# HGRN2 heads of a recurrent decoder trunk: projections at the head of each stream, chunk matmuls four to a PSUM bank

## The chip, the cores and the metric

The kernel runs on one Trainium2 chip (trn2), on all 8 of its cores. Each core takes one prompt sequence of 2048 positions and 16 of the 128 samples, with the same weights; nothing passes between cores. The metric is the device time of the slowest core, in microseconds (us).

## What is computed

Two layers act on the prompt group and on the sample group: layer 0 holds an RG-LRU branch and a Mamba-2 branch, layer 1 is HGRN2 with 16 heads of 128 key and 128 value dimensions. The change touches layer 1 alone. Cut to that, the reference is:

```
u = rmsnorm(h, norm_w) @ w_in
q, fx, v, gate = jnp.split(u, [HK_C, 2 * HK_C, 2 * HK_C + D_C], axis=-1)
g = jnp.logaddexp(jnp.log(lb), jnp.log1p(-lb) + jax.nn.log_sigmoid(fx))
k = (1.0 - lb) * jax.nn.sigmoid(-fx)
...
S_new = jnp.exp(b_last)[..., None] * S + jnp.einsum('bhisk,bhisv->bhkv', k_dec, vs)
...
o = o * lax.rsqrt(jnp.mean(o * o, axis=-1, keepdims=True) + EPS)
o = o.reshape(Bsz, L, D_C) * c_norm_w.astype(F32) * jax.nn.silu(gate.astype(F32))
h = h + o.astype(h.dtype) @ w_out
```

For every head the scan makes, chunk by chunk, the outputs o from the decayed state S (inter-chunk) and from the masked scores of the chunk itself (intra-chunk), where b is the running sum of g inside a chunk. The sample group does one such step for each of its 128 states.

## The kernel before, in words

A core goes through its prompt in two passes of 1024 columns (`TH`). The first pass carries the 16 sample columns along (1040 columns, `has_s`), the second does not. Activations lie feature-major: 128 features on the partitions, columns along the free dimension. In a pass `layer1` (line 807) works in four blocks of four heads (line 927). A block loads four weight tiles of 1024x512 (value, query, forget, gate) through a pool of five buffers, makes the value projection `vtm` for the block's four heads (64 matmuls of 128x512, lines 932 to 936), and then runs the four heads as generators, `head_gen` (line 833). After the second and the fourth block an output projection adds `mixT` to the residual (lines 938 to 941).

`run_streams` (line 301) sets the order of the work. At most two generators are in flight; the second starts once the first has taken `skew` steps, and in each round every active generator takes one step, the older first. A step is the code between two `yield`s. Each engine then executes its share of what was emitted in that order. `SKEW_H` is 8 (line 23). Two sets of buffers (`sets`, line 816) alternate between heads, with names that begin with `c_`.

A head takes these steps: (1) forget projection, evacuated by Sigmoid into `c_sg`; (2) Ln into `c_g`, then on VectorE 1 - forget and the running sum `c_B` (lines 846 to 850); (3) chunk-wise centering of the sum, written back to `c_g`, and three small vectors of differences (853 to 861); (4) exponentials `c_sce` and `c_B`; (5) query projection, evacuated by a VectorE product with `c_B` into `c_qt` (867 to 873); (6) exponential of -g and the key product `c_kt`; (7, 8) for each of eight chunks of 128 columns a score matmul, masked into `c_At`, and a transposition of the keys, copied to `c_ktm` (878 to 888); (9) key-value matmuls copied to `c_kv`; (10) the state update, three VectorE instructions a chunk, which leave a bf16 copy `c_Sbf` of each chunk's starting state (894 to 898); (11, 12) two matmuls a chunk for the output, copied to `c_g` (900 to 907); in the first pass the sample step (`hgrn_samples`, line 949); (14) Square, then for each tile of up to 512 columns a matmul with `onesF` and Ln, which sums over the partitions (911 to 915); (15) Exp and the norm product; (16) gate projection, Silu, and the product into `mixT` (921 to 924). Each chunk's scores, transposed keys, key-value product and output occupy a PSUM bank of their own, 128 columns wide; `bank()` (line 195) hands out the eight banks in turn. `proj_fm` (line 342) makes a projection: 8 matmuls into one bank for every tile of columns, then the evacuation.

The helpers `act`, `acopy`, `tt`, `ts`, `stt`, `mm` and `tp` (lines 165 to 189) emit one instruction each, so in the profile most instructions carry the line of a helper: L166 is any ScalarE activation, L169 a ScalarE copy, L186 a matmul, L189 a transposition. ACT_TABLE_LOAD rows are not in the code; they stand where ScalarE's function changes to one whose table is not loaded.

## Time and profile before

| what | us |
|---|---|
| median of 3 runs (3825.65 to 3925.19) | 3826.31 |
| the profiled execution | 3825.58 |
| its span, first to last instruction of the slowest core (core 1) | 3824.4 |
| spans of the eight cores | 3799.0 to 3824.4 |
| TensorE busy (matmuls), of the span | 2216.4 |
| VectorE busy | 1623.8 |
| ScalarE busy | 1415.8 |

All eight cores do the same work and end within 0.7% of each other, so one core's trace stands for all. Busy times are sums over the whole span; a stage may have another limit than the whole. A row of a timeline gives start, duration, engine, line, operation, output <- inputs and count, and in brackets how long the engine was idle before it and what ended that.

### The profile page before, as it was taken

Reading aid. Unit: us, or ns where it says so; the run is one execution under the profiler, and the core shown is the slowest. Engines: PE = TensorE matmul, PEld = TensorE weight load, DVE = VectorE, ACT = ScalarE, POOL = GpSimd, SP = SyncE. Lnnn points to the kernel's source line nnn. Section 1 sums busy time; section 2 is a strip of 40 time slices with the busy share of each in tenths; the row PEclk is TensorE's granted clock in tenths of the full one; section 3 lists DMA queues with packets and bytes.
Section 4 is the critical chain, followed back from the end, with each engine's and each line's share of the span. In section 5 each row is a group of like instructions: output and inputs, shape, how many; then the busy total and the mean of one; then the engine's idle time right before and its main releaser. Section 6 shows DMA issues by size and latency. Waiting matters only on the chain.

```text
span 3824.4 us, 37961 instructions; the slowest of 8 cores (3799.0 to 3824.4 us)
## 1 busy us (share of the span) xinstructions
PE 2216.4 (58%) x10574; PEld 1119.5 (29%) x10574; DVE 1623.8 (42%) x3367; ACT 1415.8 (37%) x2676; POOL 79.4 (2%) x99
## 2 busy tenths in 40 slices
PE   3558565215755655755656745665657565755674
PEld 2223232102323333333323332232223222322232
DVE  1333535554344445345353333334343445354533
ACT  1673454101232323223332327544433445354421
POOL 0000000000000000000000000000000000000000
PEclk9768786557966766866766877886868777877786
DMA  6013020334521312312203321220114030403111
GB/s 116 11 23 45 11 33 1 77 96 86 74 48 48 63 44 48 63 44 56 55 23 65 63 89 22 33 34 11 17 22 56 11 45 1 66 1 44 17 23 64
DMA packets 165106, 167.51 MB, mean 44 GB/s; under 512 B 6515, under 2 KB 147071, under 8 KB 164582
## 3 DMA queue, kind: packets, MB, share of 16 engines
q0 software_dynamic: 89488, 88.64, 16.6%
q1 hardware_dynamic: 75414, 76.44, 6.7%
q8 instruction: 93, 1.52, 0.2%
q14 instruction: 111, 0.91, 0.1%
HBM read 218.23 MB, written 35.80 MB: 66 GB/s over the span
## 4 chain that ended last, share of the span: by engine, by line
PE 44%; DVE 24%; ACT 15%; issue 9%; DMA 7%; DVEq 1%; ACTq 0%; SPq 0%; POOL 0%; POOLq 0%
PE pb L186 41%; ACT L166 4%; ACT c_sg L166 3%; PE pb L189 3%; DVE hs_S L183 2%; DVE c_B L848 2%; DMA s_S<-sbs 2%; DVE Sc L183 1%; DVE mixT L175 1%; DVE s_S L183 1%; DVE c_Sbf L179 1%; DVE ytmp L175 1%; DMA xin<-xp 1%; DVE Sc L179 1%; DVE Wt L175 1%
## 5 line engine op out<-in xcount | busy, mean ns | idle before, releaser
L186 PE MATMUL pb<-xnT,wb 128*128 128x512 bf16 (+1 forms) x3680 | 820.1, 380 | 59.8 <-DVE dgA L179 24.1
L186 PEld LDWEIGHTS pb<-xnT,wb 128*128 128x128 bf16 x3680 | 348.4, 107 | 537.3 <-issue 285.9
L166 ACT ACT_TABLE_LOAD x257 | 329.7, 1283 | 455.9 <-PE pb L186 296.4
L186 PE MATMUL pb<-mixT,wb 128*128 128x512 bf16 (+1 forms) x1280 | 242.7, 350 | 36.9 <-DVE mixT L175 33.4
L186 PE MATMUL pb<-c_sg,onesF 128*128 128x512 f32 x160 | 123.4, 865 | 181.6 <-ACT c_sg L166 181.6
L186 PE MATMUL pb<-wb,xnT 128*128 128x512 bf16 (+1 forms) x816 | 205.6, 412 | 26.2 <-DVE xnT L183 26.2
L166 ACT ACTIVATE c_sg<-pb 128x512 f32<-128x512 f32 (+1 forms) x240 | 123.4, 514 | 214.2 <-PE pb L186 168.8
L186 PE MATMUL pb<-c_qsc,hs_S 128*128 128x16 f32 x512 | 111.7, 374 | 102.8 <-DVE hs_S L183 102.8
L175 DVE TENSOR_TENSOR hT<-hT,pb 128x512 f32<-128x512 f32 x160 | 93.5, 584 | 155.6 <-PE pb L186 151.1
L186 PEld LDWEIGHTS pb<-mixT,wb 128*128 128x128 bf16 x1280 | 109.6, 100 | 169.3 <-issue 68.4
L183 DVE SCALAR_TENSOR_TENSOR c_qt<-pb,c_B 128x512 bf16<-128x512 f32 x64 | 44.3, 692 | 233.6 <-PE pb L186 221.7
L186 PEld LDWEIGHTS pb<-c_qsc,hs_S 128*128 128x128 f32 x512 | 110.4, 332 | 106.6 <-issue 106.6
L166 ACT ACTIVATE c_sg<-c_g 128x1040 f32<-128x1040 f32 (+1 forms) x32 | 33.8, 1056 | 289.0 <-DVE c_g L973 288.4
L186 PE MATMUL pb<-c_qt,c_kt 128*128 128x128 bf16 x256 | 52.3, 247 | 145.3 <-DVE c_kt L175 116.1
L186 PE MATMUL pb<-Rm,mgt 128*128 128x512 f32 x128 | 108.2, 995 | 44.3 <-DVE Rm L175 44.3
L186 PEld LDWEIGHTS pb<-wb,xnT 128*128 128x128 bf16 (+1 forms) x816 | 85.2, 105 | 140.9 <-issue 63.2
L189 PE MATMUL pb<-identB,ynb 128*128 128x128 bf16 x128 | 18.7, 301 | 178.6 <-DVE ynb L179 167.5
L186 PE MATMUL pb<-sq,onesF 128*128 128x512 f32 (+1 forms) x240 | 99.1, 574 | 18.5 <-ACT sq L166 18.5
L186 PE MATMUL pb<-c_qt,c_Sbf 128*128 128x128 bf16 x256 | 49.6, 231 | 103.7 <-DVE c_Sbf L179 103.4
L186 PEld LDWEIGHTS pb<-c_sg,onesF 128*128 128x128 f32 x160 | 35.2, 275 | 246.7 <-issue 246.7
L183 DVE SCALAR_TENSOR_TENSOR hs_S<-hs_S,hs_eg,pb 128x128 f32<-128x128 f32 x256 | 88.9, 347 | 43.7 <-PE pb L186 15.0
L183 DVE SCALAR_TENSOR_TENSOR Sc<-c_kv,c_sce,Sc 128x128 f32<-128x128 f32 x256 | 90.0, 352 | 28.0 <-DVE Sc L179 1.0
(247 smaller groups left out, 3457.7 us busy)
## 6 DMA issues: line engine op xcount, KB each, us to landing
wb<-c_w_in POOLq DMA_DIRECT2D x36, 1024.0 KB, 11.3
wb<-ab_w_in POOLq DMA_DIRECT2D x22, 1024.0 KB, 11.0
...
```

Of the source, the lines that this page charges most:

```text
L166: return C.op("act", lambda: S_.activation(out=out, in_=in_, func=func, **kw), R, W)
L175: return C.op("dve", lambda: V.tensor_tensor(out=out, in0=in0, in1=in1, op=op), R, W)
L179: return C.op("dve", lambda: V.tensor_scalar(out=out, in0=in0, scalar1=s1, scalar2=None, op0=op0), R, W)
L183: return C.op("dve", lambda: V.scalar_tensor_tensor(out=out, in0=in0, scalar=scalar, in1=in1, op0=op0, op1=op1), R, W)
L186: return C.op("pe", lambda: nc.tensor.matmul(out, lhsT=lhsT, rhs=rhs, start=start, stop=stop), R, W, inc=True)
L189: return C.op("pe", lambda: nc.tensor.transpose(out, in_, ident), R, W, inc=True)
L848: C.op("dve", lambda: V.tensor_tensor_scan(out=Bc.ap[:, 0:TH], data0=onesF.ap[:, 0:1].to_broadcast([128, TH]), data1=gg.ap[:, 0:TH], initi ...
```

## The change

The steps of a head are cut anew. The query and gate projections move to steps 2 and 3, right behind the forget projection. Since the factors they are to be multiplied with don't exist yet, the query is evacuated raw in bf16 (`c_qraw`, two ScalarE casts) and multiplied later in one 1024-wide VectorE product, and the gate is evacuated by Silu into `c_sgate` (bf16) and multiplied at the end in one product over all columns. The eight chunks are done in two halves of `HC` = 4. In each half four score matmuls share one PSUM bank, as do four transpositions, four key-value matmuls and four outputs, and each bank is evacuated by one 512-wide instruction; `c_At`, `c_ktm`, `c_kv` and `c_Sbf` hold four chunks instead of eight. A head then has 18 steps (projections 1 to 3, scan and exponentials 4 to 7, first half 8 to 11, second half 12 to 15, sample step, norm, last products), and `SKEW_H` is 4 instead of 8. Core of the diff:

```diff
-SKEW_H = int(_os.environ.get("K_SKEW_H", "8"))
+SKEW_H = int(_os.environ.get("K_SKEW_H", "4"))
...
                     proj_fm(wf[0], wf[1], fc, xnT.ap, xnT.b, ncols, ev_f)
+                    yield
+
+                    def ev_q(pb, pbb, t0, tn):
+                        if t0 < TH:
+                            acopy(qraw.ap[:, t0:t0 + tn], pb[:, 0:tn], [pbb], [qraw.b])
+                        else:
+                            C.op("act", lambda: S_.mul(out=qsc.ap[:, 0:tn], in_=pb[:, 0:tn], mul=qscale), [pbb], [qsc.b])
+                    proj_fm(wq[0], wq[1], fc, xnT.ap, xnT.b, ncols, ev_q)
+                    yield
+
+                    def ev_g(pb, pbb, t0, tn):
+                        act(sgate.ap[:, t0:t0 + tn], pb[:, 0:tn], AF.Silu, [pbb], [sgate.b])
+                    proj_fm(wg[0], wg[1], fc, xnT.ap, xnT.b, ncols, ev_g)
                     yield
                     act(gg.ap[:, 0:n], sg.ap[:, 0:n], AF.Ln, [sg.b, dv.b], [gg.b], scale=omc, bias=lbc)
...
                     act(Bc.ap[:, 0:TH], gg.ap[:, 0:TH], AF.Exp, [gg.b], [Bc.b])
-                    yield
...
-                    proj_fm(wq[0], wq[1], fc, xnT.ap, xnT.b, ncols, ev_q)
+                    stt(qt.ap[:, 0:TH], qraw.ap[:, 0:TH], qscale, Bc.ap[:, 0:TH], ALU.mult, ALU.mult, [qraw.b, Bc.b], [qt.b])
...
-                    for j in range(NCH):
+                    for hf in range(NCH // HC):
+                        c0 = hf * HC * 128
                         pa, pab = bank()
+                        for jj in range(HC):
+                            cs = slice(c0 + jj * 128, c0 + (jj + 1) * 128)
+                            mm(pa[:, jj * 128:(jj + 1) * 128], kt.ap[:, cs], qt.ap[:, cs], True, True, [kt.b, qt.b], [pab], True)
+                        tt(AtA.ap[:], pa[:, 0:HC * 128].rearrange("p (j t) -> p j t", t=128), mle.ap[:].unsqueeze(1).to_broadcast([128, HC, 128]),
+                           ALU.mult, [pab, mle.b], [AtA.b])
...
+                        acopy(ktmA.ap[:], pkv[:, 0:HC * 128].rearrange("p (j t) -> p j t", t=128), [pkb], [ktmA.b])
+                        yield
...
+                        acopy(kvA.ap[:], pS[:, 0:HC * 128].rearrange("p (j t) -> p j t", t=128), [pSb], [kvA.b])
+                        yield
...
+                        acopy(oT.ap[:, c0:c0 + HC * 128], po[:, 0:HC * 128], [pob], [oT.b])
+                        yield
...
-                    proj_fm(wg[0], wg[1], fc, xnT.ap, xnT.b, ncols, ev_g)
+                    tt(mixT.ap[:, h % 8, 0:n], oT.ap[:, 0:n], sgate.ap[:, 0:n], ALU.mult, [oT.b, sgate.b], [mixT.b[h % 8]])
                     yield
```

Three places show how instructions move. All are in the second pass, second block of `layer1`. Call the block's heads A, B, C and D; numbers behind a name tell the buffer (`c_sg_262`, `c_At_270` and so on belong to A and C, `c_sg_277`, `c_At_285` to B and D; `pb` is a PSUM bank).

TensorE at the start of the block, behind the value projection, before: forget (`wb4_5`) and query (`wb3_4`) of A, then its scores.

```order
L186 MATMUL pb7<-wb2_3,xnT_20 128x512 x8
L186 MATMUL pb0<-xnT_20,wb4_5 128x512 x8
L186 MATMUL pb1<-xnT_20,wb4_5 128x512 x8
L186 MATMUL pb2<-xnT_20,wb3_4 128x512 x8
L186 MATMUL pb3<-xnT_20,wb3_4 128x512 x8
L186 MATMUL pb4<-c_qt_262,c_kt_263 128x128
L189 MATMUL pb5<-identB_7,c_kt_263 128x128
L186 MATMUL pb6<-c_qt_262,c_kt_263 128x128
```

The same place now:

```order
L186 MATMUL pb7<-wb2_3,xnT_20 128x512 x8
L186 MATMUL pb0<-xnT_20,wb4_5 128x512 x8
L186 MATMUL pb1<-xnT_20,wb4_5 128x512 x8
L186 MATMUL pb2<-xnT_20,wb3_4 128x512 x8
L186 MATMUL pb3<-xnT_20,wb3_4 128x512 x8
L186 MATMUL pb4<-xnT_20,wb0_1 128x512 x8
L186 MATMUL pb5<-xnT_20,wb0_1 128x512 x8
L186 MATMUL pb6<-xnT_20,wb4_5 128x512 x8
L186 MATMUL pb7<-xnT_20,wb4_5 128x512 x8
L186 MATMUL pb0<-xnT_20,wb3_4 128x512 x8
L186 MATMUL pb1<-xnT_20,wb3_4 128x512 x8
L186 MATMUL pb2<-xnT_20,wb0_1 128x512 x8
```

Gate of A (`wb0_1`) and all three projections of B now stand ahead of A's first score.

VectorE, where head A's state update ends and head B's scan begins, before (`c_sg_271` and up are B's):

```order
L179 TENSOR_SCALAR c_Sbf_267<-Sc_25,c_sce_270 128x128
L179 TENSOR_SCALAR Sc_25<-Sc_25,c_sce_270 128x128
L183 SCALAR_TENSOR_TENSOR Sc_25<-c_kv_266,c_sce_270,Sc_25 128x128
L180 TENSOR_SCALAR c_sg_271<-c_sg_271,dv_14 128x1024
L848 SCALAR_TENSOR_TENSOR c_B_273<-onesF_10,c_g_272 128x1024
L172 COPY c_sc_281<-c_B_273 128x8 x2
L175 TENSOR_TENSOR c_g_272<-c_B_273,c_sc_281 128x1024
```

Now, from A's key product on:

```order
L175 TENSOR_TENSOR c_kt_269<-c_sg_262,c_B_264 128x1024
L175 TENSOR_TENSOR c_At_270<-pb4,mle_8 128x512
L180 TENSOR_SCALAR c_sg_277<-c_sg_277,dv_14 128x1024
L865 SCALAR_TENSOR_TENSOR c_B_279<-onesF_10,c_g_278 128x1024
L172 COPY c_sc_289<-c_B_279 128x8 x2
L175 TENSOR_TENSOR c_g_278<-c_B_279,c_sc_289 128x1024
L172 COPY c_sc2_290<-c_sc_289 128x1
L175 TENSOR_TENSOR c_sc2_290<-c_sc_289 128x7
L172 COPY c_sc2_290<-c_sc_289 128x1
L175 TENSOR_TENSOR c_sc2_290<-c_sc_289 128x7
L175 TENSOR_TENSOR c_sc2_290<-c_sc_289 128x8
L179 TENSOR_SCALAR c_Sbf_273<-Sc_25,c_sce_276 128x128
```

Before, B's scan (L848) stood behind all of A's state update. Now B's scan (L865) stands ahead of it: `c_Sbf_273` is the first state copy of A.

ScalarE, where the norm of the head that is ahead begins, before (head B, `c_sg_271`; A's buffers already hold head C):

```order
L166 ACTIVATE c_sce_270<-c_sc2_269 128x24
L166 ACTIVATE c_B_260<-c_g_259 128x1024
L166 ACTIVATE c_sg_271<-c_g_272 128x1024
L166 ACTIVATE c_sg_271<-pb6 128x512
L166 ACTIVATE c_sg_271<-pb7 128x512
L166 ACTIVATE c_sg_271<-c_sg_271 128x1024
L166 ACTIVATE c_B_260<-c_g_259 128x1024
L166 ACTIVATE c_sg_271<-pb2 128x512
```

Now, with A ahead:

```order
L169 COPY c_g_263<-pb6 128x512
L169 COPY c_g_278<-pb7 128x512
L166 ACTIVATE c_sg_262<-c_g_263 128x1024
L166 ACTIVATE c_sg_262<-pb0 128x512
L166 ACTIVATE c_sg_262<-pb1 128x512
L169 COPY c_ktm_286<-pb3 128x512
L166 ACTIVATE c_sg_262<-c_sg_262 128x1024
L169 COPY c_kv_287<-pb4 128x512
L169 COPY c_g_278<-pb5 128x512
L166 ACTIVATE c_sg_262<-pb6 128x512
L166 ACTIVATE c_sg_262<-pb7 128x512
L166 ACTIVATE c_sg_277<-c_g_278 128x1024
```

Before, the Square of the head ahead (third row) stood behind the exponentials of the next head. Now A's Square stands behind B's output copy (`c_g_278`), copies for B's second half stand between A's Ln and Exp, and the Sigmoid of C (`c_sg_262<-pb6`) stands between B's last output copy and B's Square.

## Rows read from the trace of the kernel before

**Rows 1.** section 1 of the page: busy time, share, instructions

```profile
PE 2216.4 (58%) x10574; PEld 1119.5 (29%) x10574; DVE 1623.8 (42%) x3367; ACT 1415.8 (37%) x2676; POOL 79.4 (2%) x99
```

**Rows 2.** eight blocks: us; PE, PEld, DVE, ACT, POOL busy; clock, DMA share, GB/s

```profile
1297.00:1549.50 252.50, 145.15 (x735) 84.18 (x732) 114.69 (x285) 81.01 (x181) 3.49 (x4) 0.67 0.24 51
...
3127.10:3291.50 164.40, 98.88 (x433) 44.94 (x432) 78.18 (x192) 77.93 (x165) 3.50 (x4) 0.74 0.17 26
...
sum 1685.20, PE 981.24 PEld 517.94 DVE 769.20 ACT 633.81 POOL 27.42; mean PE 122.65 PEld 64.74 DVE 96.15 ACT 79.23 POOL 3.43
```

**Rows 3.** the chain of waits from 3127.1 to 3291.5, shares by line

```profile
by line: PE pb L186 34.7%; issue 10.1%; ACT c_sg L166 8.6%; ACT L166 6.2%; DVE c_B L848 5.4%; DVE Sc L183 4.0%; DVE c_Sbf L179 3.5%; DVE Sc L179 3.4%; DVE c_g L183 3.1%; ACT c_B L166 3.1%; DVE c_g L175 3.0%; DVE c_sg L180 2.0%; DVE c_At L17
```

**Rows 4.** instructions by line and shape, 3127.1 to 3291.5

```profile
L166 ACT ACT_TABLE_LOAD x13 | 16.7, 1283 | 11.7 <-PE pb L186 9.5 <-DVE c_g L183 1.5
...
L169 ACT COPY c_g<-pb 128x128 f32<-128x128 f32 x32 | 8.5, 267 | 8.1 <-PE pb L186 6.3
...
L175 DVE TENSOR_TENSOR c_At<-pb,mle 128x128 bf16<-128x128 f32 x32 | 7.4, 286 | 0.6 <-PE pb L186 0.6
L169 ACT COPY c_ktm<-pb 128x128 bf16<-128x128 bf16 x32 | 7.4, 270 | 5.0 <-PE pb L189 4.8
...
L183 DVE SCALAR_TENSOR_TENSOR c_g<-c_g,vt,c_sg 128x1024 f32<-128x1024 f32 x4 | 5.1, 1279 | 9.8 <-ACT c_sg L166 9.8
...
L169 ACT CAST vtm<-pb 128x512 bf16<-128x512 f32 x8 | 4.7, 585 | 8.0 <-PE pb L186 8.0
```

**Rows 5.** timeline of ScalarE, a block's first head (start, duration)

```profile
3142.93 1.28 ACT L166 ACT_TABLE_LOAD   x1 [1.08 <-PE pb L186]
3144.22 1.28 ACT L166 ACTIVATE c_sg<-pb 128x512 f32<-128x512 f32 x2
...
3146.88 1.24 ACT L166 ACTIVATE c_g<-c_sg,dv 128x1024 f32<-128x1024 f32 x1
3154.34 0.22 ACT L166 ACTIVATE c_sce<-c_sc 128x24 f32<-128x24 f32 x1 [6.22 <-DVE c_sc L175]
```

**Rows 6.** timeline of VectorE, the same head

```profile
3148.22 0.81 DVE L180 TENSOR_SCALAR c_sg<-c_sg,dv 128x1024 f32<-128x1024 f32 x1 [18.21 <-ACT c_g L166]
...
3158.36 1.23 DVE L175 TENSOR_TENSOR c_kt<-c_sg,c_B 128x1024 bf16<-128x1024 f32 x1 [1.25 <-ACT c_B L166]
```

**Rows 7.** timeline of TensorE: projections, and scores after a wait

```profile
3033.92 4.91 PE L186 MATMUL pb<-xnT,wb 128*128 128x512 bf16 x16
...
3140.95 7.07 PE L186 MATMUL pb<-xnT,wb 128*128 128x512 bf16 x32
3159.84 0.26 PE L186 MATMUL pb<-c_qt,c_kt 128*128 128x128 bf16 x1 [11.82 <-DVE c_kt L175]
```

**Rows 8.** timeline of VectorE: two of a head's eight state copies

```profile
3033.14 0.28 DVE L179 TENSOR_SCALAR c_Sbf<-Sc,c_sce 128x128 bf16<-128x128 f32 x1
...
3034.38 0.29 DVE L179 TENSOR_SCALAR c_Sbf<-Sc,c_sce 128x128 bf16<-128x128 f32 x1
```

**Rows 9.** timeline of ScalarE: norm, and first Silu of successive heads

```profile
3014.16 1.04 ACT L166 ACTIVATE c_sg<-c_g 128x1024 f32<-128x1024 f32 x1
3017.55 0.60 ACT L166 ACTIVATE c_sg<-pb 128x512 f32<-128x512 f32 x1 [2.34 <-PE pb L186]
3020.49 0.60 ACT L166 ACTIVATE c_sg<-pb 128x512 f32<-128x512 f32 x1 [2.34 <-PE pb L186]
...
3028.57 0.60 ACT L166 ACTIVATE c_sg<-pb 128x512 f32<-128x512 f32 x1
...
3063.60 0.60 ACT L166 ACTIVATE c_sg<-pb 128x512 f32<-128x512 f32 x1
...
3099.93 0.60 ACT L166 ACTIVATE c_sg<-pb 128x512 f32<-128x512 f32 x1
```

**Rows 10.** timeline of VectorE: sample step's first and last instruction

```profile
1097.78 0.15 DVE L172 COPY hs_oh<-identF 16x16 f32<-16x16 f32 x1
...
1117.05 0.42 DVE L973 TENSOR_REDUCE c_g<-hs_od 128x16 f32<-128x256 f32 x1
```

More of the change, by code:

```diff
@@ L873, in head_gen @@
[L873 to L875 removed]
+                    act(Bc.ap[:, 0:TH], gg.ap[:, 0:TH], AF.Exp, [gg.b, qt.b], [Bc.b], scale=-1.0)
                     tt(kt.ap[:, 0:TH], sg.ap[:, 0:TH], Bc.ap[:, 0:TH], ALU.mult, [sg.b, Bc.b], [kt.b])
                     yield
[L878 to L879 removed]
+                    for hf in range(NCH // HC):
+                        c0 = hf * HC * 128
@@ L889, in head_gen @@
-                    for j in range(NCH):
-                        pS, pSb = bank()
-                        mm(pS[:, 0:128], ktmA.ap[:, j, :], vtm.ap[:, j, fc:fc + 128], True, True, [ktmA.b[j], vtm.b], [pSb], True)
-                        acopy(kvA.ap[:, j, :], pS[:, 0:128], [pSb], [kvA.b[j]])
-                    yield
-                    for j in range(NCH):
-                        ts(SbfA.ap[:, j, :], Sc.ap[:, h, :], sce.ap[:, j:j + 1], None, ALU.mult, None, [Sc.b[h], sce.b], [SbfA.b[j]])
-                        ts(Sc.ap[:, h, :], Sc.ap[:, h, :], sce.ap[:, 8 + j:9 + j], None, ALU.mult, None, [Sc.b[h], sce.b], [Sc.b[h]])
-                        stt(Sc.ap[:, h, :], kvA.ap[:, j, :], sce.ap[:, 16 + j:17 + j], Sc.ap[:, h, :], ALU.mult, ALU.add,
-                            [kvA.b[j], sce.b, Sc.b[h]], [Sc.b[h]])
@@ L899, in head_gen @@
[L899 to L907 removed]
+                        for jj in range(HC):
+                            cs = slice(c0 + jj * 128, c0 + (jj + 1) * 128)
+                            tp(pkv[:, jj * 128:(jj + 1) * 128], kt.ap[:, cs], identB.ap[:], [kt.b, identB.b], [pkb], True)
@@ new lines, in head_gen @@
+                        acopy(ktmA.ap[:], pkv[:, 0:HC * 128].rearrange("p (j t) -> p j t", t=128), [pkb], [ktmA.b])
+                        yield
+                        pS, pSb = bank()
+                        for jj in range(HC):
+                            j = hf * HC + jj
+                            mm(pS[:, jj * 128:(jj + 1) * 128], ktmA.ap[:, jj, :], vtm.ap[:, j, fc:fc + 128], True, True, [ktmA.b, vtm.b], [pSb], True)
+                        acopy(kvA.ap[:], pS[:, 0:HC * 128].rearrange("p (j t) -> p j t", t=128), [pSb], [kvA.b])
@@ new lines, in head_gen @@
+                        yield
+                        for jj in range(HC):
+                            j = hf * HC + jj
+                            ts(SbfA.ap[:, jj, :], Sc.ap[:, h, :], sce.ap[:, j:j + 1], None, ALU.mult, None, [Sc.b[h], sce.b], [SbfA.b[jj]])
+                            ts(Sc.ap[:, h, :], Sc.ap[:, h, :], sce.ap[:, 8 + j:9 + j], None, ALU.mult, None, [Sc.b[h], sce.b], [Sc.b[h]])
+                            stt(Sc.ap[:, h, :], kvA.ap[:, jj, :], sce.ap[:, 16 + j:17 + j], Sc.ap[:, h, :], ALU.mult, ALU.add,
+                                [kvA.b, sce.b, Sc.b[h]], [Sc.b[h]])
@@ new lines, in head_gen @@
+                        yield
+                        po, pob = bank()
+                        for jj in range(HC):
+                            j = hf * HC + jj
+                            cs = slice(c0 + jj * 128, c0 + (jj + 1) * 128)
+                            mm(po[:, jj * 128:(jj + 1) * 128], vtm.ap[:, j, fc:fc + 128], AtA.ap[:, jj, :], True, False, [vtm.b, AtA.b], [pob], False)
+                            mm(po[:, jj * 128:(jj + 1) * 128], SbfA.ap[:, jj, :], qt.ap[:, cs], False, True, [SbfA.b[jj], qt.b], [pob], True)
```

39 lines of the change are left out of this document (9 added, 30 removed).

## The prediction

> **What bounds the kernel now.** I read the views in this order: busy times, busy time by stretch, the chain of one stretch, then the timelines of its engines.
>
> No engine is full: TensorE is busy 58% of the span, VectorE 42%, ScalarE 37% [rows 1]. The change touches only the head loop of layer 1, which runs as eight blocks of four heads, four per pass. Cut out by their first value projection, the eight stretches sum to 1685.2 us, 44% of the span; a block of the first pass takes about 252 us (it also holds the sample step), one of the second about 165 us [rows 2]. In the second-pass block from 3127.1 to 3291.5, VectorE is busy 78.18 and ScalarE 77.93 of 164.4 us [rows 2]. So a block is not work that fills an engine but a chain: TensorE 34.7% of it, ScalarE and VectorE steps of about 1 us each for the rest [rows 3]. What counts is which step waits for which, and each engine takes its instructions in the order of the program. Two heads are in flight; a head finishes every 35.0 to 36.3 us (first Silu of successive heads at 3028.57, 3063.60 and 3099.93 [rows 9]).
>
> **The work per head hardly changes.** The three projections keep all matmuls. The 128x128 evacuations become 128x512 ones. A block's 32 transposed-key copies take 7.4 us, its 32 output copies 8.5 us, and a 512-wide ScalarE cast 585 ns [rows 4]: eight of those make 4.7 us, so a head saves 0.7 and 0.95 us; c_kv, 128 wide as well, is taken like c_ktm, 0.7. The query needs two casts that it did not need, 1.2 us back. Net 1.1 us of ScalarE a head. On VectorE the mask takes 7.4 us for 32 [rows 4], 1.85 a head; two 512-wide ones at about 0.7 (half of the 1.28 us of a 1024-wide product [rows 4], a little more for the fixed part) save 0.45, and the query and mix products, one 1024-wide piece each instead of two, about 0.2 each. Together 2.0 us a head, and only if they lie on the chain.
>
> **The block, step by step.** I take the block at 3127.14 and count from its first value matmul (heads A and B are the first pair, C and D the second). Hand-overs between engines are taken at 0.1 us (Ln of head A ends at 3148.12, VectorE starts at 3148.22 [rows 5, 6]), to TensorE at 0.25 us (3158.36 + 1.23 to 3159.84 [rows 6, 7]).
>
> Fill. Value projection to 13.8, then 16 matmuls per projection at 7.07/32 = 0.22 us each [rows 7]: forget to 17.4, query to 20.9, gate to 24.4. Before, Ln of head A ends at 3148.12, which is 21.0 [rows 5]. Now ScalarE must first evacuate query and gate: Silu load, two Silu at 0.60 [rows 9], 25.3; Ln load 1.28 and Ln 1.24 [rows 5], 27.9. That is +7.0. Scan chain to the exponentials 6.2 us as before (3148.12 to 3154.34 [rows 5]), 34.2; but head B's Sigmoid now stands between, so one more load, 35.5; exponentials 36.6; query product in one 1024-wide piece 1.3; exponential 1.1; key product 1.3: 40.5, against 32.5 before (3159.59 [rows 6]).
>
> First pair, onwards. Scores and transposes at the lower clock level, 1.2 GHz, as after the 11.82 us of idle time in before (now 5.8), taken at 0.13 us each, half of what one lasts there [rows 7]: to 41.9, c_ktm copy to 42.5. Only then does ScalarE come to Ln of B (load included, 45.1), and VectorE to B's scan chain, 6.1 us, 51.2. The first half of A's state update stands behind that scan in VectorE's order although its operands are ready at 45.7: four triplets at 1.24 us [rows 8], 56.1. Then B's query product, exponential and key product, 59.7; two masks and the wait for c_kv, 62.4; eight triplets (A's second half, B's first) to 71.3, the last state copy that TensorE needs at 70.5. ScalarE's order puts A's Square behind B's output copy: 71.7, Square 72.7 [rows 9]. Two rounds of ones matmul and Ln, 2.94 us each (3017.55 to 3020.49 [rows 9]): 78.5. Transposed-key copy of B and Exp: 80.3; norm product 1.28 [rows 4] and mix product 1.2: 82.7, and B's second half of the state queues behind them: the last state copy at 86.7, output copied at 87.8. So 59.9 us from Ln(A) to here.
>
> Second pair. TensorE has only now C's forget projection in its order. Cold, 16 such matmuls took 4.91 us [rows 7]: 92.0. Sigmoid of C with its load to 93.0, Square of B 94.0, Ln load, two rounds with TensorE warm or cold: 99.1 or 101.0; query and gate of C, three table loads (Silu, Ln, and the one before B's Ln) with the casts between: Ln(C) ends at 108.7 to 111.6. I take 109.4, nearer the warm end, because TensorE has just worked 4.9 us and then idles about 2. A pair thus costs 81.5 us where two heads cost 71.4.
>
> Drain. 109.4 + 59.9 = 169.3, Square 170.3, two ones rounds, and TensorE is free for the next block at 175.2. The gate projection that stood here (5 us) is gone, which gives back part of the fill. The next value projection then starts behind matmuls at half clock: +1.4, what the 16 cold ones lost (4.91 against 3.5 [rows 7]; between 0 and twice that). 176.6 against 165.3, the middle of the second-pass blocks: +11 us.
>
> Cross-check: 6.2% of the 164.4 us chain is table loads, 10.2 us or 8 loads of 1.283 us, of 13 in the block [rows 3, 4]. Of the new block's 15 loads I find 13 on the chain: 5 x 1.28 = 6.4 of the 11 us. The rest is the state update queueing behind the other head's scan.
>
> In the Trainium skill, the page "ScalarE: Activation LUTs", section "Table sets: the hidden batching unit", says to run all calls of one table set before switching; this change goes against it by putting Sigmoid, Silu and Ln of two heads closer. The trace agrees that each switch loads, but the section "What ACT_TABLE_LOAD costs" prices a switch at about 2.66 us with a drain, and here ScalarE goes on 1.28 us after a load starts (3142.93 to the Sigmoid at 3144.22). By the page's price the five extra loads would make +18 us a block and about 3970 in all; the row decides.
>
> First pass. The sample step takes 19.7 us on the chain (VectorE from 1097.78 to 1117.47 [rows 10]) in both kernels, and the third, 16-column tile costs both the same but for 1.6 us more in the fill. On the other side, before, the next head's query projection sits between sample step and ones matmul; now the forget projection does. A pair comes to 81.5 + 2 x 19.7 + about 3 for the third tiles, 124 us; a block to 29.5 (fill) + 124 + 59.9 + 2 x 19.7 + 1.3 + 7.4 (drain and clock), 261.5 against 252: +10 us.
>
> Two small things: the two output projections of each pass now wait for the last mix product about 1 us longer (4 x 1 = 4 us), since no gate projection covers it. Weights: TensorE waits for them only in the very first block, before the forget projection, where nothing moves; the later buffers fall free sooner: 0, or at most a few us once if the gate's block lands late.
>
> **Sum.** 4 x 11 + 4 x 10 + 4 = 88 us on the profiled execution's 3825.58 us (span 3824.4): 3913.6, so 3914. The median of the runs, 3826.31, differs by 0.7 us and makes no difference to it. Some thirty hand-overs of 0.1 us in each pair, taken 30% off, and the two clock levels at the two doubtful places move a block by about 6 us either way: 8 x 6 = 48, so 3866 to 3962 for this case alone.
>
> **Rivals.**
>
> Order does not matter, only work. If each engine always found work of the other head, a head would shorten by the 2.0 us of cheaper evacuations, 32 x 2.0 = 64 us; fill and drain (+8.0 less 5.2, eight times 3) give 24 back: 3786. Denser projections would add warm clock, up to 1.4 us for each of two projections on a head's chain, 90 us: 3696. The middle, 3740, is faster. For it: VectorE and ScalarE are under half busy in the block. Against: the in-order queues above, where A's state waits behind B's scan. It decides if a pair takes under 70 us.
>
> Only the fill is lost. If the cheaper evacuations and warmer projections pay for the queueing, the pair stays at 71 us and only fill and drain remain: 3826 + 24 = 3850, no change that can be told. For it: five of the six projections of the first pair run back to back at full clock. Against: the scan, state, norm chains of the two heads in a pair are now nearly all in sequence.
>
> TensorE stays cold. If C's and D's projections and every value projection run at half clock (0.43 us a matmul instead of 0.22), the second pair's start grows by about 7 us and the value projection by 2 more: 8 x 9 = 72 us over the forecast, 3986. For it: the granted clock of a second-pass block is only 0.74 and of a first-pass one 0.67 [rows 2]. Against: in before, bursts of 32 matmuls got to the full clock within them.
>
> **How the numbers follow.** The forecast (3866 to 3962) gets 0.62, only the fill 0.17, order does not matter 0.10, cold 0.11. A measurement of this kernel tells about 2% (77 us) from no change, so the bounds are 3750 and 3903. A third of the forecast's weight (0.20) lies below 3903 and counts as within 2%, with the fill rival's 0.17 and 0.03 of the work rival: same 0.40. Slower is the rest of the forecast and the cold case, 0.42 + 0.11 = 0.53; faster 0.07. The range runs from 3850, the fill rival, to 3975, between the forecast's upper end and the cold rival: what lies outside is the work rival and the upper half of the cold one, under 0.2.
>
> **What would show it.** Right: ScalarE's Ln of the block's first head ends 28 us after the first value matmul instead of 21; the first four state triplets of A start right behind B's scan chain, with c_kv copied 5 us earlier; 15 table loads per block; pairs 81 us apart; blocks of 176 and 261 us. Wrong: a pair under 75 us, or a state update that starts before the other head's scan, or Sigmoid and Silu sharing a load.

## The result, and the profile after the change

| | before | after |
|---|---|---|
| median of 10 runs each, us | 3827.44 | 3923.05 |
| lowest run, us | 3825.45 | 3914.02 |
| core 1: span, us | 3824.4 | 3915.4 |

The ratio is 1.0248, 95% interval [1.0234, 1.0261]: slower by 95.6 us. (Executions in which one die showed a lower clock are left out of the ratios, and of the medians given for the experiments.) The rows below are core 1's, as those of before are.

First section 1 of the page of the changed kernel, and one group of its costliest instructions (busy us, mean ns | idle us of the engine just before them, and what ended it).

```profile
PE 2223.5 (57%) x10574; PEld 1119.5 (28%) x10574; DVE 1595.9 (41%) x3079; ACT 1413.2 (36%) x2196; POOL 79.4 (2%) x99
...
L186 PE MATMUL pb<-c_qt,c_Sbf 128*128 128x128 bf16 x256 | 68.6, 268 | 367.8 <-DVE c_Sbf L179 367.8
```

Against [rows 1], VectorE has 288 instructions fewer and ScalarE 480, but ScalarE's busy time falls by 2.6 us only. The second row shows where TensorE waits now: in front of the output matmuls, 367.8 us for VectorE's state copies. The same row of before has 103.7:

```profile
L186 PE MATMUL pb<-c_qt,c_Sbf 128*128 128x128 bf16 x256 | 49.6, 231 | 103.7 <-DVE c_Sbf L179 103.4
```

Other waits became shorter; TensorE's idle time as a whole (span less busy time) grew by 83.9 us.

The windows of a first-pass and a second-pass block, in the columns of [rows 2]:

```profile
1301.00:1564.90 263.90, 141.18 (x733) 82.68 (x734) 110.82 (x244) 80.97 (x123) 3.49 (x4) 0.62 0.23 48
3178.30:3356.70 178.40, 98.54 (x434) 44.48 (x433) 75.05 (x160) 77.64 (x103) 3.50 (x4) 0.68 0.16 24
```

The blocks are 11.4 and 14.0 us longer than in [rows 2], with no more work in them. The granted clock is lower (0.68 against 0.74 in the second-pass block), but TensorE is not busy for longer (98.54 against 98.88): what grew is idle time. Over all eight: +48.5 us in the second pass (11.5, 14.0, 11.8, 11.2), +38.2 in the first (5.5, 11.3, 11.4, 10.0), +7.4 in the four output projections, -3.1 in the rest of the kernel. Together that is 91.0, by which core 1's span grew.

The chain of waits of the second-pass block, by line, answers [rows 3]:

```profile
by line: PE pb L186 37.0%; issue 10.9%; ACT c_sg L166 5.6%; DVE Sc L183 5.3%; DVE c_Sbf L179 4.7%; DVE Sc L179 4.3%; DVE c_B L865 3.7%; ACT L166 3.5%; ACT c_B L166 3.5%; DVE c_kt L175 2.8%; DVE c_qt L183 2.8%; ACT c_g L166 2.1%; DVE c_g L17
```

The state update (`Sc`, `c_Sbf`) has 14.3% of 178.4, 25.5 us, where it had 10.9% of 164.4, 17.9. Table loads (ACT L166) have 3.5%, 6.2 us, less than the 10.2 of before, though the block has two more of them, by its groups of instructions:

```profile
L166 ACT ACT_TABLE_LOAD x15 | 19.2, 1283 | 14.3 <-DVE c_sc L175 7.4 <-PE pb L186 6.7
L186 PE MATMUL pb<-c_qt,c_Sbf 128*128 128x128 bf16 x32 | 8.6, 268 | 44.6 <-DVE c_Sbf L179 44.6
L175 DVE TENSOR_TENSOR c_At<-pb,mle 128x512 bf16<-128x512 f32 x8 | 5.5, 690 | 16.2 <-PE pb L189 16.2
...
L169 ACT COPY c_g<-pb 128x512 f32<-128x512 f32 x8 | 4.7, 585 | 34.2 <-PE pb L186 34.2
```

The wide evacuations last as long as the prediction took: 690 ns for a mask, 585 for an output (0.7 and 0.585).

Then VectorE's timeline in the first pair of that block, which starts at 3178.26 (start, duration, [idle before, releaser]).

```profile
3225.81 2.28 DVE L865 TENSOR_TENSOR_SCAN c_B<-onesF,c_g 128x1024 f32<-128x1024 f32 x1
...
3231.21 0.28 DVE L179 TENSOR_SCALAR c_Sbf<-Sc,c_sce 128x128 bf16<-128x128 f32 x1
...
3260.06 1.28 DVE L183 SCALAR_TENSOR_TENSOR c_g<-c_g,vt,c_sg 128x1024 f32<-128x1024 f32 x1 [1.36 <-ACT c_sg L166]
...
3262.59 0.28 DVE L179 TENSOR_SCALAR c_Sbf<-Sc,c_sce 128x128 bf16<-128x128 f32 x1
```

The scan at 3225.81 is head B's; head A's first state copy starts behind it at 3231.21. Later the state copies of B's second half stand behind A's norm product (3260.06) and begin at 3262.59. ScalarE had copied A's key-value product 5.8 us before A's first state copy (3224.89 + 0.56 to 3231.21):

```profile
3206.76 1.24 ACT L166 ACTIVATE c_g<-c_sg,dv 128x1024 f32<-128x1024 f32 x1
...
3214.21 1.28 ACT L166 ACT_TABLE_LOAD   x1 [3.61 <-DVE c_sc L175]
...
3223.74 1.24 ACT L166 ACTIVATE c_g<-c_sg,dv 128x1024 f32<-128x1024 f32 x1
3224.89 0.56 ACT L169 COPY c_kv<-pb 128x512 f32<-128x512 f32 x1
...
3251.28 1.06 ACT L166 ACTIVATE c_sg<-c_g 128x1024 f32<-128x1024 f32 x1
...
3267.10 0.58 ACT L169 COPY c_g<-pb 128x512 f32<-128x512 f32 x1 [6.64 <-PE pb L186]
...
3289.55 1.24 ACT L166 ACTIVATE c_g<-c_sg,dv 128x1024 f32<-128x1024 f32 x1
```

And TensorE in the same stretch: all six projections of A and B in one piece, then it waits, and the forget projection of C comes 88.5 us into the block.

```profile
3193.94 20.88 PE L186 MATMUL pb<-xnT,wb 128*128 128x512 bf16 x96
3220.74 0.58 PE L186 MATMUL pb<-c_qt,c_kt 128*128 128x128 bf16 x4 [5.92 <-DVE c_kt L175]
...
3231.64 0.26 PE L186 MATMUL pb<-c_qt,c_Sbf 128*128 128x128 bf16 x1 [8.38 <-DVE c_Sbf L179]
...
3266.80 5.58 PE L186 MATMUL pb<-xnT,wb 128*128 128x512 bf16 x16
```

### The profile page after: what moved, and what is told of

Same layout as the page of the kernel before. It is cut to its first block, busy times and chain, and to the rows that moved or that the text cites. A ratio compares the mean times of both kernels' runs of the same rounds, so it can differ in the third digit from the quotient of the medians.

```text
span 3934.4 us, 34975 instructions; the slowest of 8 cores (3909.9 to 3934.4 us)
## 1 busy us (share of the span) xinstructions
PE 2223.5 (57%) x10574; PEld 1119.5 (28%) x10574; DVE 1595.9 (41%) x3079; ACT 1413.2 (36%) x2196; POOL 79.4 (2%) x99
## 3 DMA queue, kind: packets, MB, share of 16 engines
q0 software_dynamic: 89488, 88.64, 16.7%
## 4 chain that ended last, share of the span: by engine, by line
PE 45%; DVE 25%; ACT 14%; issue 9%; DMA 6%; DVEq 1%; ACTq 0%; SPq 0%; POOL 0%; POOLq 0%
PE pb L186 42%; ACT L166 4%; PE pb L189 3%; ACT c_sg L166 2%; DVE hs_S L183 2%; DVE Sc L183 2%; DVE c_Sbf L179 2%; DVE Sc L179 2%; DMA s_S<-sbs 1%; DVE s_S L183 1%; DVE c_B L865 1%; DVE ytmp L175 1%; ACT c_B L166 1%; DVE c_qt L183 1%; DVE mixT L175 1%
## 5 line engine op out<-in xcount | busy, mean ns | idle before, releaser
L186 PE MATMUL pb<-xnT,wb 128*128 128x512 bf16 (+1 forms) x3680 | 754.8, 361 | 50.6 <-DVE dgA L179 24.1
L186 PEld LDWEIGHTS pb<-xnT,wb 128*128 128x128 bf16 x3680 | 330.3, 103 | 471.1 <-issue 193.1
L186 PE MATMUL pb<-c_qt,c_Sbf 128*128 128x128 bf16 x256 | 68.6, 268 | 367.8 <-DVE c_Sbf L179 367.8
L186 PE MATMUL pb<-c_sg,onesF 128*128 128x512 f32 x160 | 134.7, 939 | 115.1 <-ACT c_sg L166 115.1
L183 DVE SCALAR_TENSOR_TENSOR c_g<-c_g,vt,c_sg 128x1040 f32<-128x1040 f32 (+1 forms) x32 | 41.4, 1293 | 318.1 <-ACT c_sg L166 318.1
L186 PEld LDWEIGHTS pb<-c_qt,c_Sbf 128*128 128x128 bf16 x256 | 27.3, 107 | 424.3 <-issue 424.3
L180 DVE TENSOR_SCALAR c_sg<-c_sg,dv 128x1040 f32<-128x1040 f32 (+1 forms) x32 | 26.1, 817 | 295.3 <-ACT c_g L166 295.3
L186 PEld LDWEIGHTS pb<-c_qsc,hs_S 128*128 128x128 f32 x512 | 110.4, 332 | 107.0 <-issue 107.0
L169 ACT COPY c_g<-pb 128x512 f32<-128x512 f32 x64 | 37.5, 585 | 277.9 <-PE pb L186 277.9
L166 ACT ACTIVATE c_sg<-pb 128x512 f32<-128x512 f32 x160 | 82.3, 514 | 152.4 <-PE pb L186 148.3
L186 PE MATMUL pb<-Rm,mgt 128*128 128x512 f32 x128 | 110.7, 1016 | 41.8 <-DVE Rm L175 41.8
L186 PE MATMUL pb<-c_qt,c_kt 128*128 128x128 bf16 x256 | 38.6, 305 | 145.9 <-DVE c_kt L175 145.9
L183 DVE SCALAR_TENSOR_TENSOR hs_S<-hs_S,hs_eg,pb 128x128 f32<-128x128 f32 x256 | 88.8, 347 | 42.3 <-PE pb L186 13.3
## 6 DMA issues: line engine op xcount, KB each, us to landing
wb<-ab_w_out POOLq DMA_DIRECT2D x8, 1024.0 KB, 10.2
```

The costliest lines, as they stand in the source:

```text
L166: return C.op("act", lambda: S_.activation(out=out, in_=in_, func=func, **kw), R, W)
L169: return C.op("act", lambda: S_.copy(out=out, in_=in_), R, W)
L180: return C.op("dve", lambda: V.tensor_scalar(out=out, in0=in0, scalar1=s1, scalar2=s2, op0=op0, op1=op1), R, W)
L183: return C.op("dve", lambda: V.scalar_tensor_tensor(out=out, in0=in0, scalar=scalar, in1=in1, op0=op0, op1=op1), R, W)
L186: return C.op("pe", lambda: nc.tensor.matmul(out, lhsT=lhsT, rhs=rhs, start=start, stop=stop), R, W, inc=True)
```

## The experiments

The change has four parts: projections in front, 512-wide banks, the two halves of four chunks in sequence, spacing 4 (`SKEW_H`, the steps by which the second head starts later). Ratios are to the kernel before, run again beside each group of experiments. The two theories to begin with: (1) the prediction's, two heads in near step queue behind one another on engines that work in program order; (2) a rival for each part. "Wait" in the table is TensorE's idle time in front of the 32 output matmuls that need `c_Sbf`, in the second block of the second pass on core 1; the first-pass block is the second of its pass.

| kernel | front | banks | halves | spacing | ratio to before, interval | first-pass block, us | second-pass block, us | wait, us |
|---|---|---|---|---|---|---|---|---|
| before | no | 128 | together | 8 | 1 | 252.6 | 164.4 | 13.3 |
| changed | yes | 512 | in sequence | 4 | 1.0248 [1.0234, 1.0261] | 263.9 | 178.4 | 44.6 |
| e1 | yes | 512 | in sequence | 9 | 1.0428 [1.0378, 1.0478] | 269.6 | 184.0 | 35.2 |
| e2 | yes | 128 | in sequence | 4 | 1.0385 [1.0314, 1.0456] | 262.9 | 175.5 | 44.8 |
| e3 | no | 512 | together | 8 | 0.9943 [0.9905, 0.9982] | 247.3 | 163.9 | 18.3 |
| e4 | query only | 512 | in sequence | 4 | 1.0304 [1.0283, 1.0325] | 259.8 | 185.8 | 40.1 |
| e5 | yes | 512 | together | 8 | 0.9843 [0.9819, 0.9866] | 248.7 | 153.5 | 10.8 |
| e6 | no | 512 | in sequence | 9 | 1.0616 [1.0599, 1.0632] | 283.3 | 191.2 | 56.2 |
| e9 | yes | 512 | together | 4 | 1.0172 [1.0125, 1.0219] | 247.9 | 182.1 | 43.7 |
| e10 | yes | 512 | state and output in sequence | 8 | none | 262.3 | 171.0 | 26.0 |

**e1, spacing alone.**

```diff
-SKEW_H = int(_os.environ.get("K_SKEW_H", "4"))
+SKEW_H = int(_os.environ.get("K_SKEW_H", "9"))
```

> The changed kernel with the second head starting 9 steps behind the first instead of 4, so that successive heads are evenly spaced (9 and 9 steps) as they were before (8 and 9). If the loss comes from the order (two heads nearly in lock-step, A's state update queued behind B's scan, A's Square behind B's output copy), a pair falls from 82.8 us to about 72 and the whole to 3923 - 16 x 10 = about 3760 to 3840. If it comes from front-loading itself (query and gate evacuated ahead of Ln) or from the table loads, the spacing hardly matters: 3900 to 3940.

Measured 3974.32, above both expected ranges. Slower, not faster: the spacing by itself is not what costs, as long as the halves run in sequence. VectorE shows the last products of three successive heads, and between them what the second half of a head's state update stands behind:

```profile
3295.95 1.23 DVE L175 TENSOR_TENSOR mixT<-c_g,c_sgate 128x1024 bf16<-128x1024 f32 x1
...
3315.30 2.28 DVE L865 TENSOR_TENSOR_SCAN c_B<-onesF,c_g 128x1024 f32<-128x1024 f32 x1
3317.50 0.26 DVE L179 TENSOR_SCALAR c_Sbf<-Sc,c_sce 128x128 bf16<-128x128 f32 x1
...
3337.17 1.23 DVE L175 TENSOR_TENSOR mixT<-c_g,c_sgate 128x1024 bf16<-128x1024 f32 x1
...
3377.92 1.23 DVE L175 TENSOR_TENSOR mixT<-c_g,c_sgate 128x1024 bf16<-128x1024 f32 x1
```

A head takes 41.2 and 40.8 us, so two take 82: as many as a pair of the changed kernel (82.8, from the Ln at 3206.76 to the one at 3289.55). Even spacing doesn't help because the second half of the state still stands behind the next head's scan: its key-value product was copied by 3311.91, its first state copy starts at 3317.50. What differs from the changed kernel is the tail: behind the third head's last product the fourth's comes 16.1 us later in the changed kernel (3344.21 to 3360.27) and 23.5 here (to 3401.40), and the block is 5.6 us longer.

**e2, wide banks taken back** (each chunk its own bank and evacuation, all else as changed).

```diff
-                        pa, pab = bank()
                         for jj in range(HC):
+                            pa, pab = bank()
...
-                        tt(AtA.ap[:], pa[:, 0:HC * 128].rearrange("p (j t) -> p j t", t=128), mle.ap[:].unsqueeze(1).to_broadcast([128, HC, 128]),
+                            tt(AtA.ap[:, jj, :], pa[:, 0:128], mle.ap[:], ALU.mult, [pab, mle.b], [AtA.b[jj]])
```

> The changed kernel, same order and spacing 4, but each chunk again in a PSUM bank of its own with 128-wide evacuations. If the order is the loss and the four-wide banks a small gain, this is slower than the changed kernel by what the wide evacuations save, up to 2.0 us a head or 64 us: 3935 to 3985. If the four-wide banks are the loss (a mask or copy waits for four matmuls), it is faster than 3923, towards 3827.

The ratio, 1.0385 [1.0314, 1.0456], comes from two executions only, 3945.30 and 3991.82, which differ by 1.2%; it can't tell what the banks are worth. The blocks can. The second-pass block of e2 on core 1, and the same on core 5:

```profile
3197.70:3373.20 175.50, 99.52 (x433) 45.53 (x432) 77.30 (x184) 84.23 (x175) 3.49 (x4) 0.69 0.17 24
...
3173.30:3348.80 175.50, 99.70 (x434) 45.47 (x433) 77.30 (x184) 84.27 (x175) 3.50 (x4) 0.69 0.18 24
```

The seven blocks behind the first differ from the changed kernel's by -2.9 to +3.6 us each on core 1, and by -1.1 together; core 5 as a whole took 3907.7 us, in the changed kernel 3913.8. So in this order the wide banks are neither the loss nor a gain that shows, although ScalarE is busy for 84.2 us of a second-pass block without them and 77.6 with them. Neither theory was borne out: e2 is neither slower by what the wide evacuations were to save nor faster.

**e3, wide banks alone** (on the kernel before, the same edit the other way round; scores of both halves, then both state products, as before).

> The kernel before with its own order and spacing, only with four chunks to a PSUM bank. By the order theory the wide evacuations save up to 1.9 + 0.45 us a head where they lie on the chain (the query casts are not added here): 3750 to 3820. If the four-wide banks are the loss: 3840 or more.

Measured 3802.63, ratio 0.9943: worth 0.6%, within the expected range.

**e4, gate projection late** (changed kernel, its gate projection and Silu moved back to the head's end).

> The changed kernel with the gate projection and its Silu put back to the end of the head (the query stays in front, spacing 4). If the loss is the gate standing ahead of Ln (3.5 us of matmuls, a load and two Silu, 6 us at the start of each pair), the 16 pairs gain 6 us each and lose some of it at the end: 3830 to 3890. If the loss is the lock-step of the two heads, the gate's matmuls and Silu come back between the norm and the next head, and little is gained: 3900 to 3960.

Measured 3933.13, ratio 1.0304 [1.0283, 1.0325]: the gate in front is not the loss either.

**e5, halves together again, spacing 8.** With none of the parts alone at fault, the order of the halves was left. The core of the edit:

```diff
-                    for hf in range(NCH // HC):
+                    for hf in range(2):
...
+                    for hf in range(2):
                         pS, pSb = bank()
...
-                        for jj in range(HC):
-                            j = hf * HC + jj
-                            ts(SbfA.ap[:, jj, :], Sc.ap[:, h, :], sce.ap[:, j:j + 1], None, ALU.mult, None, [Sc.b[h], sce.b], [SbfA.b[jj]])
+                    for j in range(NCH):
+                        ts(SbfA.ap[:, j, :], Sc.ap[:, h, :], sce.ap[:, j:j + 1], None, ALU.mult, None, [Sc.b[h], sce.b], [SbfA.b[j]])
```

> The changed kernel, but the eight chunks of a head go together again: both halves' scores, then both halves' state products, one state update of eight chunks, then both halves' outputs (still in 512-wide banks), with spacing 8 as before the change; the three projections stay in front. The query cast borrows the transposed-key tile and the gate is written straight into the mix tile, to make room; no work is added. Theory 'halves in sequence': what costs is that TensorE's queue now runs state half 0, output half 0, scores half 1, state half 1 one behind the other, so unsplit it is back near the kernel before: 3790 to 3840, ratio 0.99 to 1.005. Theory 'projections in front': it stays slow, 3880 to 3950, ratio 1.015 to 1.035. My own theory on record (in-order queues with two heads in near step) says something between, since the spacing goes back too: 3830 to 3880.

Measured 3765.94, ratio 0.9843: the fastest kernel of this study, 1.6% faster than before, with the projections in front. TensorE of its second-pass block shows how (B's forget projection, A's state products, B's other projections, A's last outputs; the last row is B's scores):

```profile
3125.24 5.54 PE L186 MATMUL pb<-xnT,wb 128*128 128x512 bf16 x16
3130.62 0.61 PE L186 MATMUL pb<-vtm,c_ktm 128*128 128x128 bf16 x8
3131.07 7.07 PE L186 MATMUL pb<-xnT,wb 128*128 128x512 bf16 x32
...
3139.29 0.22 PE L186 MATMUL pb<-c_qt,c_Sbf 128*128 128x128 bf16 x1 [0.43 <-DVE c_Sbf L179]
3140.53 0.22 PE L186 MATMUL pb<-c_qt,c_Sbf 128*128 128x128 bf16 x1 [0.97 <-DVE c_Sbf L179]
...
3155.85 0.59 PE L186 MATMUL pb<-c_qt,c_kt 128*128 128x128 bf16 x4 [6.94 <-DVE c_kt L175]
```

B's query and gate projections (7.07 us, both in the row at 3131.07) run while VectorE updates A's state, and only the last two of eight output matmuls wait, 1.4 us together. VectorE comes to B's scan behind the whole of A's state update, not between:

```profile
3142.21 0.81 DVE L180 TENSOR_SCALAR c_sg<-c_sg,dv 128x1024 f32<-128x1024 f32 x1 [0.97 <-ACT c_g L166]
3142.93 2.28 DVE L865 TENSOR_TENSOR_SCAN c_B<-onesF,c_g 128x1024 f32<-128x1024 f32 x1
...
3153.35 1.23 DVE L175 TENSOR_TENSOR mixT<-c_g,mixT 128x1024 bf16<-128x1024 f32 x1
...
3215.96 1.22 DVE L175 TENSOR_TENSOR mixT<-c_g,mixT 128x1024 bf16<-128x1024 f32 x1
```

Two heads take 3215.96 - 3153.35 = 62.6 us. All three expectations missed: 3830 to 3880 under my own theory, and the nearest, 3790 to 3840 under 'halves in sequence', too. Against e3 the gain lies in the second pass (153.5 against 163.9); the first-pass block is no shorter (248.7 against 247.3).

**e6, halves in sequence alone** (on the kernel before, with e3's banks; spacing 9, so that the next forget projection stands where it stood).

> The kernel before (query projection late, gate projection at the end of the head), with the 512-wide banks, but the two halves of four chunks in sequence as in the changed kernel, spacing 9 so that the next head's forget projection stands where it stood. Theory 'halves in sequence': slow, 3880 to 3930, ratio 1.015 to 1.03. Theory 'projections in front': near the run with the wide banks alone, 3800 to 3830, ratio 0.995 to 1.00. Against the changed kernel with spacing 9 (ratio 1.043) the first theory wants little difference, the second 4%.

Measured 4057.97, ratio 1.0616: more than either theory expected, and 6.8% slower than e3, from which it differs by the sequence of the halves, one step of spacing, and buffers for four chunks instead of eight. With projections in front (e1) the same sequence costs less, 5.9% over e5.

**e7 and e8, no table switches in the heads** (changed kernel and kernel before; forget gate and output gate become Exp and are not the reference's).

```diff
-                        act(sg.ap[:, t0:t0 + tn], pb[:, 0:tn], AF.Sigmoid, [pbb], [sg.b])
+                        act(sg.ap[:, t0:t0 + tn], pb[:, 0:tn], AF.Exp, [pbb], [sg.b], scale=-0.01)
...
-                        act(sgate.ap[:, t0:t0 + tn], pb[:, 0:tn], AF.Silu, [pbb], [sgate.b])
+                        act(sgate.ap[:, t0:t0 + tn], pb[:, 0:tn], AF.Exp, [pbb], [sgate.b], scale=0.01)
```

> The changed kernel with the heads' Sigmoid and Silu replaced by Exp with a scale of -0.01 and 0.01, so that every ScalarE function of a head is in one table and no load stands in a block; forget gate and output gate are thus not those of the reference. Compare it with the kernel before, changed in the same way. Theory 'five more table loads on the chain of a block' (the prediction's cross-check, 5 x 1.28 us x 8 = 51 of 96 us): the distance between the two falls from 96 to about 45 us. Theory of the profile's own chain (5 loads of a block of the changed kernel on it, 8 of one before): taking the loads away saves about 8 x 6.4 = 51 us here and 8 x 10.2 = 82 there, and the distance grows to about 125.

> The kernel before with the heads' Sigmoid and Silu replaced by Exp in the same way (forget gate and output gate not those of the reference). By its chain of one block, 8 loads of 1.28 us, it gains about 82 us: 3740, ratio 0.978. Its distance to the changed kernel without switches is what counts: 45 us if five more loads lie on the changed kernel's chain, about 96 if loads are no part of it, about 125 if the changed kernel hides more of its loads than the one before.

The profiled executions took 3821.69 and 3767.76 us, 53.9 apart, where the kernels with switches are 95.6 apart: near the 45 of the loads theory, far from the 96 and 125 of the others. (e8 is 28 us slower than the 3740 expected.) The windows of the second-pass block, of e7 and then of e8:

```profile
3107.30:3272.40 165.10, 95.25 (x434) 43.16 (x433) 75.03 (x160) 57.80 (x88) 3.50 (x4) 0.70 0.17 26
```

```profile
3094.30:3251.50 157.20, 97.65 (x434) 44.61 (x433) 77.81 (x192) 61.53 (x153) 3.50 (x4) 0.75 0.18 27
```

Without loads the block of the changed kernel falls by 13.3 us (178.4 to 165.1), that of before by 7.2 (164.4 to 157.2). So table loads are 6.1 us of the 14.0 by which this block grew, and 41.7 of the 95.6 over the whole kernel; the other 54 are there without any load. The view of the chain had said the opposite (6.2 us of loads after, 10.2 before).

**e9, e5 at spacing 4.**

> The kernel of the run with projections in front and the eight chunks together, spacing 4 instead of 8: against the changed kernel this undoes nothing but the sequence of the halves. Theory 'halves in sequence': without it the spacing costs little, 3770 to 3840, ratio 0.985 to 1.005. Theory of the prediction (two heads in near step queue behind one another on the in-order engines, with or without halves): most of the loss stays, 3860 to 3920, ratio 1.01 to 1.025.

Measured 3890.90, ratio 1.0172: with the halves together, spacing 4 costs 3.3% over e5, and nothing else differs. The window of its second-pass block has the same work as e5's and 28.6 us more; its first-pass block (247.9) is as short as e5's (248.7). VectorE shows the queueing:

```profile
3175.17 0.28 DVE L179 TENSOR_SCALAR c_Sbf<-Sc,c_sce 128x128 bf16<-128x128 f32 x1
...
3185.30 1.22 DVE L175 TENSOR_TENSOR c_kt<-c_sg,c_B 128x1024 bf16<-128x1024 f32 x1
...
3198.91 1.28 DVE L183 SCALAR_TENSOR_TENSOR c_g<-c_g,vt,c_sg 128x1024 f32<-128x1024 f32 x1 [9.16 <-ACT c_sg L166]
3200.30 1.23 DVE L175 TENSOR_TENSOR mixT<-c_g,mixT 128x1024 bf16<-128x1024 f32 x1
3201.45 0.28 DVE L179 TENSOR_SCALAR c_Sbf<-Sc,c_sce 128x128 bf16<-128x128 f32 x1
```

A's state starts behind B's scan (3175.17; its second key-value copy had ended 7 us before, 3167.43 + 0.59). B's key product stands behind A's eight state steps, and B's state behind A's norm product, for which VectorE idles 9.16 us.

What the changed kernel adds to e9, the sequence of the halves, has opposite effects in the two passes. The second-pass block is 3.7 us shorter with it (178.4 against 182.1): there spacing 4 alone makes the loss. The first-pass block is 16.0 us longer (263.9 against 247.9): there spacing 4 costs nothing while the halves stay together, and the sequence makes the loss. VectorE in the first pair of that block, changed kernel (starts at 1301.03), then e9 (starts at 1281.65):

```profile
1405.52 1.24 DVE L175 TENSOR_TENSOR mixT<-c_g,c_sgate 128x1040 bf16<-128x1040 f32 x1
1406.68 0.28 DVE L179 TENSOR_SCALAR c_Sbf<-Sc,c_sce 128x128 bf16<-128x128 f32 x1
...
1411.46 0.15 DVE L172 COPY hs_oh<-identF 16x16 f32<-16x16 f32 x1
```

```profile
1383.22 1.24 DVE L175 TENSOR_TENSOR mixT<-c_g,mixT 128x1040 bf16<-128x1040 f32 x1
1384.38 0.15 DVE L172 COPY hs_oh<-identF 16x16 f32<-16x16 f32 x1
```

In the changed kernel the second half of B's state stands behind A's norm and mix products, and B's sample step (`hs_oh`) behind that, 110.4 us into the block. In e9 all of B's state stands ahead of A's products, and B's sample step starts at 102.7. The 7.7 us between them come once in each of the two pairs.

**e10, only state and output in sequence.** e5, but state of half 0, output of half 0, state of half 1, output of half 1; scores and state products of both halves stay ahead.

> Projections in front, spacing 8, both halves' scores and state products first, but then state update of half 0, output of half 0, state update of half 1, output of half 1. On VectorE the other head's scan and scale steps now stand between the two state updates, as in the changed kernel; on TensorE no scores stand behind an output. Theory 'TensorE's queue: scores and state products of half 1 behind the output of half 0': all is well here, 3760 to 3800, ratio 0.983 to 0.993. Theory 'VectorE's queue: the second state update behind the other head's scan' (a term of the prediction): the loss comes back in good part, 3840 to 3920.

The profiled execution took 3898.17 (another 3893.39), against 3765.94 of e5: VectorE's queue is enough to bring 132 us back. Its timeline, where half 0 of A's state ends and half 1 begins:

```profile
3214.77 0.35 DVE L183 SCALAR_TENSOR_TENSOR Sc<-c_kv,c_sce,Sc 128x128 f32<-128x128 f32 x1
3220.87 0.81 DVE L180 TENSOR_SCALAR c_sg<-c_sg,dv 128x1024 f32<-128x1024 f32 x1 [5.76 <-ACT c_g L166]
3221.60 2.28 DVE L865 TENSOR_TENSOR_SCAN c_B<-onesF,c_g 128x1024 f32<-128x1024 f32 x1
3223.80 0.26 DVE L179 TENSOR_SCALAR c_Sbf<-Sc,c_sce 128x128 bf16<-128x128 f32 x1
```

All operands of half 1 are there (both key-value products were copied by 3211.4), and VectorE idles 5.76 us for ScalarE's Ln of B, then scans, then goes on: 8.7 us (3215.12 to 3223.80) before four triplets that could have started. TensorE waits it out:

```profile
3224.21 0.26 PE L186 MATMUL pb<-c_qt,c_Sbf 128*128 128x128 bf16 x1 [6.91 <-DVE c_Sbf L179]
```

That does not acquit TensorE's queue. The profiled execution of e1 took 208 us more than e5's. The 76 us beyond e10 go with scores and state products in sequence as well, with buffers for four chunks instead of eight, and with one more step of spacing; no run parts these.

## Why the prediction came out, and where it did not

**The sum.** 88 us predicted, 95.6 measured (91.0 on core 1). Second-pass blocks +11 predicted, +11.2 to +14.0 measured; first-pass +10 predicted, +5.5 for the first block and +10.0 to +11.4 for the rest; output projections 4 predicted, 7.4 measured; the rest of the kernel nothing predicted, -3.1 measured. So the sum comes out closer than its terms, which is partly luck. Two terms had another cause than the text gave. In the first block "where nothing moves" is wrong: TensorE waited 12.63 us for weights before, and 2.16 + 5.62 = 7.8 us after, 4.9 of the missing 5 us. The same wait is 10.2 us in e1, so whether the change moved it stays open. And the output projections hardly wait longer for the last mix product, 0.1 to 0.6 us each; their first seven matmuls, now behind the ones matmuls, take 2.9 to 3.2 us instead of 1.67.

**The steps of the block**, from its first value matmul:

| step | predicted | measured |
|---|---|---|
| value projection ends | 13.8 | 15.7 |
| Ln of A ends | 27.9 | 29.7 |
| A's scores start | 40.7 | 42.5 |
| Ln of B ends | 45.1 | 46.7 |
| A's first state copy, behind B's scan | 51.2 | 53.0 |
| A's Square starts | 71.7 | 73.0 |
| norm and mix products end | 82.7 | 84.4 |
| B's second output copied | 87.8 | 89.4 |
| forget projection of C ends | 92.0 | 94.1 |
| Ln of C ends | 109.4 | 112.5 |
| block ends | 175.2, with the clock's 1.4 176.6 | 178.4 |

The whole first pair is 1.3 to 1.9 us late, and that is the value projection: 15.8 us where it had 13.98 before, behind a gate projection. The prediction had this as +1.4 at the block's end. The second slip is in front of Ln of C, a pair of 82.8 instead of 81.5: the forget projection of C took 5.58 us instead of 4.91, and the second round of ones matmuls ran at a granted clock of 0.50 (2.01 us at 3277.55; the first, at 1.00, took 1.10), which the stated 108.7 to 111.6 had allowed for (112.5 less the 1.8 that the pair started late is 110.7).

**The cause.** The text named "the state update queueing behind the other head's scan"; e10 shows this by itself to cost 132 us over e5, and e9 shows that near step (two heads 4 steps apart) brings it about even with the halves together, 3.3% over e5. In the changed kernel near step makes the loss in the second pass, as the prediction had it. In the first pass the loss is another of its steps, "B's second half of the state queues behind them", there with the sample step behind it: from Ln to Ln a first-pass pair takes 126.4 us, where 124 was summed, and 118.1 in e9, where near step alone costs nothing. And the prediction took projections in front and near step for one thing. e5 parts them: projections in front of an order that keeps the state update whole are a gain of 1.0% on top of the banks. Its rival "order does not matter, only work" priced the same work at 3740 and set the point at which it decides at a pair under 70 us; with a pair of 62.6, e5 came to 3766. That rival's condition holds in e5's order; it does not in the order of this change.

The two parts of the order don't add up: spacing 4 alone costs 3.3% over e5, halves in sequence at spacing 9 alone 5.9%, both 4.1%. The rows of e1 and e9 suggest why: either part takes away the same cover, TensorE's projections beside the state update; no run shows that by itself. Once it is gone, closer heads even save the tail of a block (e1 against the changed kernel). Why spacing 4 is harmless in the first pass with the halves together (247.9) was not tried.

**The cheaper evacuations.** The prediction took 2.0 us a head off, if they lie on the chain. By e2 they save nothing that shows in this order, by e3 0.6% in the order before. `c_kv`, "taken like c_ktm, 0.7", went from 5.9 to 4.7 us a block, 0.3 a head.

**The cross-check.** "5 x 1.28 = 6.4 of the 11 us" for table loads: the chain of the changed kernel contradicts it (5 loads, not 13), but taking the loads out in both kernels gives 6.1 us. The difference was right, in part by luck: each count is about 3 us too high (13 loads are 16.7 us and taking all 15 out gave 13.3; 8 are 10.2 and taking all 13 out gave 7.2), and that cancels. The view was misleading; where the chain runs past A's exponentials it goes through TensorE's 96 projection matmuls and a piece called "issue", in which the load at 3214.21 stands. In the Trainium skill, the page "ScalarE: Activation LUTs", section "Table sets: the hidden batching unit", asks for all calls of one set before a switch. The 13.3 us that this block gains without switches agree with it; the 15 loads last 15 x 1.28 = 19.2 us, so some 6 of them were hidden.

**The rivals.** "TensorE stays cold" (3986) did not happen: C's forget projection took 5.58 us and the value projections 13.97 to 16.7, not twice the warm time throughout. Its price did not fit its condition either: 64 matmuls at 0.43 us are 27.5 us, some 12 more than the forecast had for a value projection, not 2. "Only the fill is lost" (3850) needed a pair of 71.
